# Adding three gated branch projections on TensorE, in the matmuls that transpose them

## The diff under test

The three gated products of a half are kept in three tiles. `turn m0` and `turn m1` become three matmuls by the identity for each 128 columns, which add in PSUM. Each transpose is moved one unit on: `m0` behind the unit (br 2,1), `m1` behind (wo 1,0). The wait of one late weight load counts the six products instead of the two sums.

```diff
-    put(first, ("br", 0, 1), ("turn", "m0"))
-    put(first, ("wo", 0, 0), ("turn", "m1"))
+    put(first, ("br", 2, 1), ("turn", "m0"))
+    put(first, ("wo", 1, 0), ("turn", "m1"))
...
+MIX_PARTS = [max(n for n, u in enumerate([u for u in UNITS if u[0] == "br"]) if u[2] == m) + 1 for m in range(2)]
...
+        def mix_part(br, half):
+
+            return ((mix_t[:, :], o_tmp[:, :])[half], mix[:, half, :], x2[:, CH * half:CH * half + CH])[br]
...
-                    sp.wait_ge(mix_done, 2)
+                    sp.wait_ge(mix_done, 6)
...
-                        turn(step, (mix_done, int(w[1]) + 1), lambda i: mix[:, int(w[1]), P * i:P * i + P])
+                        m = int(w[1])
+                        b, which, uses = t_bank(step)
+                        pe.wait_ge(mix_done, MIX_PARTS[m])
+                        take(t_free, which, uses)
+                        for i in range(4):
+                            to = b[:, ROWS * i:ROWS * i + ROWS]
+                            for br in range(3):
+                                op = pe.matmul(to, mix_part(br, m)[:, P * i:P * i + P], ident[0:ROWS, 0:ROWS], start=br == 0, stop=br == 2)
+                        op.then_inc(t_done, 1)
...
-                    dst = mix[:, u[2], :] if u[1] == 1 else mix_t[:, :]
-                    own(dve)
-                    dve.scalar_tensor_tensor(dst, g, 1.0, b[0:ROWS, :], ALU.add, ALU.mult).then_inc(free[which], 1)
-                    if u[1] != 1:
-                        dve.wait_ge(free[which], uses + 1)
-                        op = dve.tensor_tensor(mix[:, u[2], :], mix[:, u[2], :], mix_t[:, :], ALU.add)
-                        if u[1] == 2:
-                            op.then_inc(mix_done, 1)
-                        else:
-                            done(op)
-                    else:
-                        dve.wait_ge(free[which], uses + 1)
+                    dve.scalar_tensor_tensor(mix_part(u[1], u[2]), g, 1.0, b[0:ROWS, :], ALU.add, ALU.mult).then_inc(free[which], 1)
+                    dve.wait_ge(free[which], uses + 1)
+                    dve.sem_inc(mix_done, 1)
```

## The computation

```python
y_a = fox_attention(fq, fk, fv, ff) @ w_br_a[l]
y_b = (cb * causal_dwconv(cc * cx, sc_conv_w[l])) @ w_br_b[l]
y_c = nsa_attention(...) @ w_br_c[l]
mix = jax.nn.sigmoid(ga) * y_a + jax.nn.sigmoid(gb) * y_b + jax.nn.sigmoid(gc) * y_c
x = x + mix @ w_o[l]
h2 = rmsnorm(x, norm_ffn_g[l])
u, v = jnp.split(h2 @ w_up[l], 2, axis=-1)
u = causal_dwconv(u, ffn_conv_w[l])
x = x + (jax.nn.silu(u) * v) @ w_down[l]
```

## Baseline

| | us |
|---|---|
| time, median of 3 runs (lowest, highest) | 345.76 (345.62, 347.31) |
| time of the profiled execution | 346.02 |
| its span on the slowest core | 344.2 |
| spans of the 8 cores | 342.0 to 344.2 |
| PE busy in the span | 320.9 (93%) |
| DVE busy | 252.7 (73%) |
| ACT busy | 209.0 (61%) |

### One profiled run, no edit

How to read it: one execution, slowest core, us unless ns; L and a number is a source line. 1 busy time by engine, 2 the same in 40 slices (tenths; PEclk the granted TensorE clock), 3 DMA queues, 4 the chain that set the end, 5 groups by cost and what they waited for, 6 DMA issues and landing times.

```text
span 344.2 us, 4451 instructions; the slowest of 8 cores (342.0 to 344.2 us)
## 1 busy us (share of the span) xinstructions
PE 320.9 (93%) x1633; PEld 217.7 (63%) x1633; DVE 252.7 (73%) x353; ACT 209.0 (61%) x262; POOL 16.5 (5%) x22
## 2 busy tenths in 40 slices
PE   8999699999999989879979999978999999999991
PEld 8887575886877676556646666544545455555760
DVE  0496968848862866898958887999759767675983
ACT  2595529676543466575656766645559757476674
POOL 1004000000000000000230000000130000000000
PEclk9999899999999989999989999999999999999998
DMA  7999969231230999749996688935899999999601
GB/s 147 317 318 294 347 228 295 82 120 47 79 124 13 316 307 350 239 147 312 312 338 232 194 255 277 305 104 169 273 304 319 356 335 337 347 347 339 203 0 30
DMA packets 13168, 81.41 MB, mean 236 GB/s; under 512 B 1564, under 2 KB 2012, under 8 KB 4315
## 3 DMA queue, kind: packets, MB, share of 16 engines
q1 hardware_dynamic: 13147, 81.13, 73.0%
HBM read 80.86 MB, written 0.26 MB: 236 GB/s over the span
## 4 chain that ended last, share of the span: by engine, by line
PE 55%; DVE 26%; issue 8%; ACT 8%; POOL 2%; DVEq 0%; ACTq 0%; POOLq 0%
PE acc L912 6%; PE acc L743 5%; PE acc L744 5%; DVE w_lo L1341 5%; PE acc L745 5%; PE out L912 4%; DVE lo_h L1341 3%; PE out L778 3%; ACT w_hi L1114 3%; PE out L1073 2%; DVE p_f L1505 2%; PE score L931 2%; PE turn L952 2%; DVE fox_k L1355 2%; PE score L928 2%
## 5 line engine op out<-in xcount | busy, mean ns | idle before, releaser
L1341 DVE TENSOR_TENSOR w_lo<-raw,w_hi 128x2048 fp32r<-128x2048 f32 (+1 forms) x33 | 68.9, 2092 | 20.5 <-ACT w_hi L1114 19.3
L1114 ACT ACTIVATE w_hi<-raw 128x2048 fp32r<-128x2048 f32 (+1 forms) x33 | 57.7, 1756 | 23.0 <-PE acc L745 9.4
L1237 ACT ACTIVATE p_f<-p_f,top 68x512 f32<-68x512 f32 x24 | 17.4, 726 | 25.4 <-DVE top L1508 24.8
L743 PE MATMUL acc<-w_hi,hw_hi 128*68 128x512 f32 x68 | 27.3, 401 | 0.0
L744 PE MATMUL acc<-w_hi,hw_lo 128*68 128x512 f32 x68 | 27.1, 398 | 0.0
L1341 DVE TENSOR_TENSOR lo_more<-raw_more,w_hi 128x2048 fp32r<-128x2048 f32 x8 | 18.3, 2289 | 5.9 <-ACT w_hi L1114 5.3
L745 PE MATMUL acc<-w_lo,hw_hi 128*68 128x512 f32 x56 | 22.4, 400 | 0.0
L1341 DVE TENSOR_TENSOR w_lo<-raw,hi_x 128x2048 fp32r<-128x2048 f32 x7 | 16.0, 2285 | 1.8 <-ACT hi_x L1114 1.6
L1114 ACT ACTIVATE hi_x<-raw 128x2048 fp32r<-128x2048 f32 x7 | 13.4, 1912 | 6.2 <-PE acc L745 4.1
L1114 ACT ACTIVATE w_hi<-raw_more 128x2048 fp32r<-128x2048 f32 x8 | 15.3, 1914 | 2.0 <-PE acc L745 2.0
L931 PE MATMUL score<-w_hi,a_t 128*128 128x512 f32 x40 | 16.4, 409 | 0.0
(11 more groups left out here) (372 smaller groups left out, 791.6 us busy)
## 6 DMA issues: line engine op xcount, KB each, us to landing
raw<-units SPq DMA_DIRECT2D x38, 1024.0 KB, 9.0
raw_more<-units SPq DMA_DIRECT2D x15, 1024.0 KB, 12.3
raw_h<-units SPq DMA_DIRECT2D x8, 1024.0 KB, 13.7
raw_x<-units SPq DMA_DIRECT2D x6, 1024.0 KB, 12.0
raw<-units SPq DMA_DIRECT2D x6, 512.0 KB, 13.4
raw_last<-units SPq DMA_DIRECT2D x2, 1024.0 KB, 11.8
x_t<-xt SPq DMA_DIRECT2D x3, 580.0 KB, 13.2
w_sb<-w SPq DMA_DIRECT2D x2, 512.0 KB
```

Source lines behind the costliest of these rows:

```text
L743: pe.matmul(to, hi, whi, start=first, stop=False)
L1114: return act.activation(dst, src, ACT.Copy, **kw)
L1237: act.activation(p, p, ACT.Exp, scale=slope(i), bias=top[:, i:i + 1], accum_out=sums[:, i:i + 1]).then_inc(exp_done, 1)
L1341: dve.tensor_tensor(lo_of(n)[:, part], raw_of(n)[:, part], hi_of(n)[:, part].bitcast(F), ALU.subtract).then_inc(w_lo_done, 1)
```

## On the chip

The kernel now needs 2.2% more time.

The changed kernel took 353.6 us (median of 4 runs, 353.5 to 353.75), the kernel before 346.5 (4 runs, 345.62 to 347.31). The ratio is 1.022, 95% interval 1.019 to 1.0249: slower, by about 7 us, and beyond the range of the prediction. Some executions are left out of every time and ratio here, because two or more cores showed a lower granted clock in them (in one of the kernel before, two cores stood at a clock of 0.91 and took 352 us, where the other six took 341.7 to 345.5).

The account below looks back on a forecast made before the run. The prediction took VectorE to set the pace around the change, with TensorE waiting, then TensorE busy from 240 us. Its terms, +1.25 - 2.15 + 2.0 = +1.1 us, gave 346.8 us, range 345.5 to 348.0.

Parts of the forecast that it names:

- bare hand-overs: Between each moved transpose and its reading unit: rounding on ScalarE 0.40 us, remainder on VectorE 0.43 us, no longer hidden behind matmuls.
- VectorE sets the pace and its additions hold the transposes up: From 226.6 us VectorE never pauses; TensorE idles 1.72 us before the second transpose; four additions, 2.76 us, come off VectorE.
- A delay that stands when the output projection is over reaches the end whole: From 240 us TensorE is busy without a gap, so a delay standing after the output projection is carried fully to the end.
- The first output unit starts 1.25 us later, held by a remainder behind three splits on VectorE: First half: the remainder waits behind three gating steps and three splits, so the unit begins at about 235.9 instead of 234.64.
- Twelve matmuls instead of four cost 0.5 us more: Second half: twelve adding matmuls replace four transposes, which took 0.50 us to ScalarE's start; estimated 0.5 us more.
- The way to a clear slowdown is a second hand-over of 3 us or a falling clock, 348.2 us: Second hand-over takes 3 us instead of 2, or clock falls in longer pauses: 348.2 us; slower by over 0.5%: chance 0.28.
- 2.15: Second half: the stop before the second output unit, 1.72 us idle plus transposes of 0.46, goes: about 2.15 us saved.
- the predicted 2.0 of the second hand-over: One unit after the removed stop: twelve matmuls, rounding 0.40, remainder 0.43 and hops between engines, 2.0 us in all.

## Review

### Why the prediction was wrong: the right path, with one price missing and one too small

The kernel became slower by two causes of about the same size: the matmuls that add while they transpose keep TensorE busy for 3.85 us more (net, both halves), and TensorE's clock falls to half in the pauses behind the moved transposes, which costs another 4.3 us on the slowest core. The two bare hand-overs at the new places add 1.9 us. What VectorE saves, 2.0 us, does not pay for them. Of what the prediction missed, the clock is the larger part. The 2.2% split up by kernels that differ from line to line as the first column says (ratios to the kernel before, so each difference is good to some 0.4%; stage length is the time from the first matmul of the last branch unit but one to the first of the MLP):

| kernel | its ratio | difference to the line above | stage length |
|---|---|---|---|
| VectorE no longer adds (two products left out, plain transposes, old places; compared with the kernel before) | 0.9916 | -0.84% | 20.9 to 18.9 us |
| TensorE adds: 24 passes instead of 4, twice (old places) | 1.0051 | +1.35% | to 22.75 |
| transposes one unit later, TensorE kept busy in the pauses by matmuls that nobody reads | 1.0097 | +0.46% | to 24.65 |
| TensorE left to pause: the clock falls | 1.022 | +1.23% | to 28.97 on the slowest core |

Point by point:

- *VectorE sets the pace and its additions hold the transposes up.* Right. With the additions away, plain transposes at the old places and two products left out, the kernel took about 343.6 us, 0.9916 of before, and the two waits for them fell from 1.39 and 1.72 us to 0.36 and 0.72.
- *A delay that stands when the output projection is over reaches the end whole.* Right. The prediction rested it on a window that ends at 260 us; the traces show that from the end of the stage to the end of the span it is 96.0 to 96.1 us on all eight cores of both kernels. On the slowest core the stage grew by 8.1 us and the span by 7.5 (344.2 to 351.7), as that core began its stage 0.6 us earlier.
- *The first output unit starts 1.25 us later, held by a remainder behind three splits on VectorE.* Nearly right as a mechanism, and too small: it starts 2.0 us later (9.39 us after the stage's start instead of 7.39). With plain transposes at the new places it was held by VectorE's split, as foreseen, and started at 9.15. The sum took 2.23 us for a split that its own row has at 2.28; a split and a gating step follow the last ones in 3.03 us and not in the 2.92 of the sum. In the changed kernel itself VectorE then stands idle for 0.16 us until ScalarE's rounding is done, which waits for the adding matmuls: they hold the remainder last, and cost another 0.24.
- *Twelve matmuls instead of four cost 0.5 us more.* This step failed. They were priced like transposes. In the trace of after the second transposes begin at 244.39 and ScalarE starts at 247.22, 2.8 us instead of 0.5, so 2.3 us more. A transpose of 128 columns shows as one pass in the trace (4 records for four); a matmul of float32 by the identity shows as two (24 for twelve), and each pass loads 128 columns of weights. The kernel before has such matmuls in its MLP, where the gated half is turned by an identity (line 1032), and its chain of work that ended last gives their price beside that of plain transposes and of passes with 68 columns of weights:

```profile
206.69 0.49 PE out L1073 x8
...
262.82 0.25 PE turn L952 x4
...
264.97 0.84 PE turn L1032 x8
```

Eight passes take 0.84 us with 128 columns of weights and 0.49 with 68, four transposes 0.25. By the row of 0.84 us, 24 passes come to 2.5 us; 2.64 were measured. Among these float32 matmuls, which stream 64 or 68 columns, the spacing goes with the columns of weights: 0.110 us (2.64 over 24) and 0.061 (0.49 over 8). The plain transposes do not follow it: they load 128 columns too, and come 0.06 us apart. The Trainium skill, page "TensorE: Matmul & The Clock Gate", section "LDWEIGHTS (loading the stationary operand)", gives a load as its columns divided by 1.2 in ns, by which an estimate is 107 ns for 128 columns and 57 for 68. The trace agrees for the float32 matmuls, with 110 and 61 ns, and not for the plain transposes, with 62 ns (0.25 us over 4) for 128 columns.

- *The way to a clear slowdown is a second hand-over of 3 us or a falling clock, 348.2 us.* The clock was named, but as a rival with a small price, although on one core of the kernel before it had already fallen behind the 1.72 us wait (stage 22.5 instead of 20.9 us). At half clock a matmul of 512 columns takes 0.43 us instead of 0.23, and 22 of them ran so on the slowest core: 22 x 0.2 = 4.4 us, against the 4.3 us by which its stage exceeds that of the kernel in which TensorE was kept busy. On cores where one place fell it is 1.3 to 1.5 us. With the pauses filled by matmuls that nobody reads no place fell, and the kernel took 350.2 us, 3.4 less. The Trainium skill, page "TensorE: Matmul & The Clock Gate", section "Part 1: The HAM clock gate", says that the clock stands at 1.2 or 2.4 GHz by how busy TensorE has been of late. The trace agrees with the two levels: the granted clock is 0.50 or 1.00, and in between only over stretches that hold both.

So the sum, +1.1 us where the stage grew by 8.1, missed on two terms: 2.3 us instead of 0.5 for the matmuls of the second half, and the clock, which had none and cost 4.3 us. A third, the delay of the first half, was 0.75 us short. With the measured terms and without the clock the same sum comes out: 2.0 - 2.15 + 3.85 (244.39 to 248.24, for the predicted 2.0 of the second hand-over) = 3.7 us, and the stage of the kernel in which TensorE was kept busy is 3.75 us longer than before. That the time is set by the slowest of eight cores adds to the clock's price: six cores lost the clock once and two twice. Of these two one began the stage 2.9 us earlier and ended at 348.8 us, before a core that fell once (350.6); the other, with 351.7, is the time.

Left open is what about the passes and the pause the clock answers to. With two transposes on each of 8 cores there are 16 places. In the changed kernel it fell at 10 of 16 places behind 24 short passes and a pause of 1.05 us; at none of 16 behind the same passes without the pause; at none of 8 behind four transposes and a pause of 1.05 us; at 7 of 8 behind four transposes and a pause of 3.18 us; at 1 of 16 where the passes stood at the old places, with a wait of 0.36 us or none ahead of them; and, in the kernel before, at 1 of 8 behind a pause of 1.72 us and none of 8 behind one of 1.39. That the pause counts is shown by filling it. That the passes ahead of it count rests on 5 of 8 second places against none of 8, one execution each, and neither was varied in steps.

### What to carry to other kernels

Price a matmul by the identity from a row of the same form (a matmul of the same type with as many columns of weights), not from a transpose, even if both do the same rearrangement: here four transposes took 0.25 us and twelve such matmuls 2.64. Before moving a producer directly ahead of its reader, count the bare hand-over twice: once as time (here 1.05 us), and once as a pause that may halve TensorE's clock for the next microseconds (here 1.3 to 4.3 us on a core). On eight cores that risk counts at its worst, since the slowest core is the time.

### What the runs showed of the hardware

Four matmuls of 512 columns that nobody reads, placed in a pause of 1.05 us, were worth 3.4 us of the kernel's time (1.022 to 1.0097). They cost nothing in the stage, since TensorE would have waited anyway: the first output unit starts 9.40 us after the stage's start with them and without.

How long the clock stays down differs from core to core within one execution: in the changed kernel 6 to 8 matmuls ran at half speed at most of the places that fell, and 14 at one place on each of the two cores that lost most.
